# Reordering the units of a gated-linear-attention stage on three engines of an eight-core trunk kernel

## The edit

Three lists change inside a GLA unit; no operation is added, removed or resized.

- VectorE: the mask of the scores, gate product 0, states 0 and 1, gate product 1, normed output 0, state 2, normed output 1, state 3. Before: mask, states 0 and 1, gate product 0, normed 0, gate product 1, normed 1, states 2 and 3.
- TensorE: the key projection of unit j+1 is issued ahead of the second pair of state updates instead of behind it.
- GpSimd: Sb 0, 1, 2, y 0, Sb 3, sum of squares, y 1. Before: Sb 0, 1, y 0, Sb 2, y 1, Sb 3, sum of squares.

```diff
@@ pool_gla
                     e.tensor_scalar(self.Sb[g % 8], self.state[g % 2], self.dec[jg % 3][:, i:i + 1], 1.0, op0=ALU.mult,
                                     op1=ALU.mult).then_inc(s.q_S, 1)
-                    if j >= 1 and i in (1, 2):
-                        y(j - 1, i - 1)
+                    if j >= 1 and i == 2:
+                        y(j - 1, 0)
                 e.wait_ge(s.a_osq, 2 * jg + 2)
                 if jg >= 1:
                     e.wait_ge(s.p_N, jg)
                 e.tensor_tensor(self.osum, self.osq[0], self.osq[1], op=ALU.add).then_inc(s.q_os, 1)
+                if j >= 1:
+                    y(j - 1, 1)
@@ pe_gla
             if 0 < j + 1 < 16:
                 v(j + 1, 0)
+            if j < 15 and j + 1 >= 0:
+                k(j + 1)
             if j >= 0:
                 U(j, 1)
@@
             if 0 <= j + 1 < 16:
-                k(j + 1)
                 q(j + 1)
             if j >= 0:
                 O(j)
@@ dve_gla
-        def gates(j):
+        def gated(j, v2):
+            jg = 16 * b + j
+            sg = self.sg[v2]
+            e.wait_ge(s.a_gg, 2 * jg + v2 + 1)
+            e.tensor_tensor(sg[:], banks[1 if v2 == 0 else 4][:, :], sg[:], op=ALU.mult).then_inc(s.d_gg, 1)
+
+        def normed(j, v2):
             jg, h = 16 * b + j, j // NG
-            for v2 in range(2):
-                n = 2 * jg + v2
-                sg, tt = self.sg[v2], self.tt[v2]
-                e.wait_ge(s.a_gg, n + 1)
-                e.tensor_tensor(sg[:], banks[1 if v2 == 0 else 4][:, :], sg[:], op=ALU.mult).then_inc(s.d_gg, 1)
-                e.wait_ge(s.a_rsb, jg + 1)
-                if n >= 2:
-                    e.wait_ge(s.q_yg, n - 1)
-                if jg == 16 and v2 == 0:
-                    e.wait_ge(*self.stored(2, 15))
-                e.scalar_tensor_tensor(tt[:], banks[6 + v2][:, :], self.vcols[:, 2 * h + v2, 6:7], self.rsb,
-                                       op0=ALU.mult, op1=ALU.mult).then_inc(s.d_ot, 1)
+            n = 2 * jg + v2
+            e.wait_ge(s.a_rsb, jg + 1)
+            if n >= 2:
+                e.wait_ge(s.q_yg, n - 1)
+            if jg == 16 and v2 == 0:
+                e.wait_ge(*self.stored(2, 15))
+            e.scalar_tensor_tensor(self.tt[v2][:], banks[6 + v2][:, :], self.vcols[:, 2 * h + v2, 6:7], self.rsb,
+                                   op0=ALU.mult, op1=ALU.mult).then_inc(s.d_ot, 1)
@@
                 e.tensor_tensor(self.attm[jg % 2], banks[3][:, :].rearrange("p (a b) -> p a b", a=4), M4, op=ALU.mult
                                 ).then_inc(s.d_att, 1)
+                if j >= 1:
+                    gated(j - 1, 0)
                 state(j, 0)
                 state(j, 1)
                 if j >= 1:
-                    gates(j - 1)
+                    gated(j - 1, 1)
+                    normed(j - 1, 0)
                 state(j, 2)
+                if j >= 1:
+                    normed(j - 1, 1)
                 state(j, 3)
@@
-        gates(15)
+        for v2 in range(2):
+            gated(15, v2)
+            normed(15, v2)
```

## The computation

```python
def gla(q, k, v, log_a):                      # chunks of 64 tokens
    bcum = jnp.cumsum(la, axis=2)
    q_dec = qf * jnp.exp(bcum)
    k_inv = kf * jnp.exp(-bcum)
    k_end = kf * jnp.exp(b_last[:, :, None] - bcum)
    att = jnp.einsum('bnthk,bnshk->bnhts', q_dec, k_inv)
    att = jnp.where(mask, att, 0.0)
    o_intra = jnp.einsum('bnhts,bnshv->bnthv', att, vf)
    def step(state, xs):
        qd, ke, vc, bl = xs
        o = jnp.einsum('bthk,bhkv->bthv', qd, state)
        state = jnp.exp(bl)[..., None] * state + jnp.einsum('bshk,bshv->bhkv', ke, vc)
        return state, o
    ...

def odd_layer(...):
    h, gate_res = ada_modulate(x, c, norm_g, ada_w, ada_b)
    gq, gk, gv, glr, sq, sk, sv, gate = _split(h @ in_w, ODD_SIZES)
    log_a = jax.nn.log_sigmoid((glr @ gate_w + gate_b).astype(jnp.float32)) / GLA_TAU
    yc = rmsnorm(gla(...), gla_norm_g).reshape(B_, S, GLA_VW)
    yd = stick_breaking(...)
    y = jnp.concatenate([yc, yd], axis=-1) * jax.nn.silu(gate)
    return x + gate_res * (y @ out_w)
```

## The kernel as it stood

| what | value |
|---|---|
| median of 3 runs | 2330.0 us (2327.11 to 2354.74) |
| the profiled execution | 2331.81 us; span of its slowest core (core 3) 2330.3 us |
| spans of the 8 cores | 2317.8 to 2330.3 us |
| TensorE matmul busy | 2199.7 us (94%) |
| VectorE busy | 1529.2 us (66%) |
| ScalarE busy | 1166.7 us (50%) |
| GpSimd busy | 1020.1 us (44%) |
| chain that ended last | TensorE 77%, DMA 8%, VectorE 6%, issue 5% |

### Profiler output for the unedited kernel

How to read it: one execution, slowest core, us unless ns; L and a number is a source line. 1 busy time by engine, 2 the same in 40 slices (tenths; PEclk the granted TensorE clock), 3 DMA queues, 4 the chain that set the end, 5 groups by cost and what they waited for, 6 DMA issues and landing times.

```text
span 2330.3 us, 47451 instructions; the slowest of 8 cores (2317.8 to 2330.3 us)
## 1 busy us (share of the span) xinstructions
PE 2199.7 (94%) x15612; PEld 1263.6 (54%) x15612; DVE 1529.2 (66%) x1643; ACT 1166.7 (50%) x2155; POOL 1020.1 (44%) x761
## 2 busy tenths in 40 slices
PE   3699999999999999999899999898999899999997
PEld 1246744444764445666466666443566566666543
DVE  1877513567651456555698989688555598999845
ACT  2634312233431224676667666354667666667521
POOL 2510133110013312544588888422454488888800
PEclk8799999999999999999999999999999999999999
DMA  9556344857743583352577886975342378767953
GB/s 181 128 111 141 72 73 104 253 138 119 149 89 58 118 254 91 62 88 38 84 130 121 128 134 116 226 221 141 73 83 51 56 124 134 125 116 133 172 179 145
DMA packets 355259, 288.77 MB, mean 124 GB/s; under 512 B 290128, under 2 KB 306752, under 8 KB 355024
## 3 DMA queue, kind: packets, MB, share of 16 engines
q1 hardware_dynamic: 333408, 207.34, 37.8%
q0 software_dynamic: 21616, 78.39, 22.5%
HBM read 242.31 MB, written 50.33 MB: 126 GB/s over the span
## 4 chain that ended last, share of the span: by engine, by line
PE 77%; DMA 8%; DVE 6%; issue 5%; ACT 2%; POOL 2%; DVEq 0%; SPq 0%; ACTq 0%; POOLq 0%
PE bank L968 28%; PE bank L1140 13%; PE bank L1407 11%; PE bank L1393 5%; PE bank L1065 5%; PE bank L1456 5%; PE bank L1439 4%; DMA arena<-arena 3%; PE bank L1232 2%; DMA arena<-xs_scratch 1%; DMA wr<-pool_waT 1%; DMA arena<-x 1%; DVE arena L1894 1%; DVE sg L2129 1%; POOL arena L832 1%
## 5 line engine op out<-in xcount | busy, mean ns | idle before, releaser
L2207 DVE TENSOR_TENSOR_SCAN arena<-arena,bank 128x2048 f32<-128x2048 f32 (+15 forms) x256 | 604.3, 2405 | 73.6 <-ACT arena L1800 72.1
L968 PE MATMUL bank<-hT,wr 128*128 128x512 bf16 x2560 | 576.6, 380 | 10.3 <-DVE sg L2129 6.2
L832 POOL TENSOR_TENSOR arena<-arena 128x2176 bf16<-128x2176 f32 x128 | 487.8, 3811 | 143.2 <-DVE arena L2207 132.7
L1800 ACT ACTIVATE arena<-bank 128x512 f32<-128x512 f32 (+3 forms) x640 | 337.2, 537 | 206.3 <-PE bank L1439 153.0
L968 PEld LDWEIGHTS bank<-hT,wr 128*128 128x128 bf16 x2560 | 247.3, 98 | 303.9 <-issue 20.5
L1407 PE MATMUL bank<-hT,wr 128*128 128x512 bf16 x1536 | 390.3, 380 | 2.9 <-ACT tt L1830 2.4
L1140 PE MATMUL bank<-yT,ow 128*128 128x512 bf16 x1024 | 231.8, 379 | 0.0
L1439 PE MATMUL bank<-arena 128*128 128x512 bf16 (+3 forms) x640 | 218.2, 348 | 11.4 <-ACT arena L1800 11.2
L1407 PEld LDWEIGHTS bank<-hT,wr 128*128 128x128 bf16 x1536 | 144.2, 98 | 155.5 <-issue 6.2
L1140 PE MATMUL bank<-arena,wr 128*128 128x512 bf16 x896 | 206.4, 379 | 0.0
L2011 DVE SCALAR_TENSOR_TENSOR arena<-bank,abT,arena 128x512 f32<-128x512 f32 x120 | 88.5, 748 | 119.9 <-PE bank L1140 119.4
(11 more groups left out here) (187 smaller groups left out, 3154.1 us busy)
## 6 DMA issues: line engine op xcount, KB each, us to landing
wr<-odd_in_w POOLq DMA_DIRECT2D x56, 512.0 KB, 8.5
arena<-xs_scratch SPq DMA_DIRECT2D x55, 512.0 KB, 7.8
arena<-x SPq DMA_DIRECT2D x48, 512.0 KB, 8.3
wr<-even_in_w POOLq DMA_DIRECT2D x32, 512.0 KB, 9.8
y_scratch<-yT SPq DMA_DIRECT2D x64, 256.0 KB, 3.8
xs_scratch<-arena SPq DMA_DIRECT2D x32, 512.0 KB, 4.7
arena<-y_scratch SPq DMA_DIRECT2D x28, 512.0 KB, 8.3
out<-arena SPq DMA_DIRECT2D x28, 512.0 KB, 2.7
```

The costliest lines, as they stand in the source:

```text
L832: e.tensor_tensor(self.w[m % 3], self.P[m % NP][:, 1:PW + 1], self.P[m % NP][:, 0:PW], op=ALU.subtract).then_inc(s.q_w, 1)
L968: mm = e.matmul(pb[:, :], w[:, kc, :], self.hT[:, kc, tg * 512:(tg + 1) * 512], start=(kc == 0), stop=(kc == 7))
L1800: e.activation(self.P[m % NP][:, base + k0:base + k0 + w], banks[G % 3][:, 0:w], AF.Sigmoid, scale=-QS).then_inc(s.a_g, 1)
L2207: e.tensor_tensor_scan(row, row, bass.AP(one.tensor, one.offset, [[512, 128], [0, hi - lo]]), 1.0, op0=ALU.mult, op1=ALU.mult).then_inc(s. ...
```

## Measured

The kernel now needs 0.61% less time.

| | before | after |
|---|---|---|
| median time | 2330.6 us | 2319.5 us |
| ratio, 95% interval | | 0.9939 (0.9918 to 0.9960) |
| span of the slowest core | 2330.3 us | 2318.8 us |
| period of a GLA unit (median) | 13.09 us | 12.66 us |

The kernel became faster by 0.6% (0.4% to 0.8%), 11 us by the medians. The ratio compares fast runs alone, of which three of the kernel before lie near 2355 us, and therefore shows a slightly larger gain than the medians do (0.9952). The median unit lost 0.43 us; 28 of the 32 GLA units had a wait to lose, which is 12.0 us together.

What follows compares the result with a forecast made beforehand. TensorE was taken to bound the kernel in the two GLA stages, except for one wait per unit. 2330 us, less 15 (30 units x 0.5), plus 1 for units that bind, gave 2316 us, 8 times in 10 between 2310 and 2325.

Steps and rivals of the forecast that it cites:

- the hole around the state pair: TensorE's wait before the key projection: 0.1 us ahead of the pair, 0.4 behind; 30 x 0.5 = 15 us goes.
- units where something else binds: GLA units in which an operation moved back binds in turn: a loss of 1 us counted.
- That the hole goes: Gate product ends near 1034.8, before the value projection ends; the key projection follows at 1035.4 without a hole.
- The margin of the outputs: O(j) could start at 1039.15; Sb of state 2 ready near 1038.6, second normed output near 1038.75: 0.4 us left.
- the strongest way to the other side: O(j) waits for delayed state 2 and its Sb, or second normed output: 0.7 us hole replaces 0.5, giving 2336 us.
- GpSimd's second gated product: y 1 on GpSimd, later in the new order: claimed to be needed only by the next gate; no size given.

## Review

### Why the prediction was right, and what it did not see

The main cause: before the change TensorE lost 0.48 us in each of 28 GLA units, because the key projection waited for PSUM bank 1, which VectorE freed only behind the mask and two state updates, and because the state pair ahead of the projection had waited for those states too. With the three reorderings together the median unit went from 13.09 to 12.66 us, 28 x 0.43 = 12.0 us, and the kernel from 2330.6 to 2319.5 us (ratio 0.9939, 0.9918 to 0.9960).

- **Where the time is.** The forecast was that the hole around the state pair is all that the change can win: 0.5 us in each of 30 units, 15 us, less 1 us for units where something else binds. The place was right, and so was the size of the hole: before, the key projection started 2.45 us behind the start of the value projection, and 1.75 + 0.22 us of that are work, so it was 0.48 us. The number of units was wrong. The wait stands 28 times in the profile, as the first two key projections of a stage wait for no gate product and the last unit is followed by none. And something binds a little in every unit, not in a few: the query projection is through at 1036.92 and the outputs start at 1036.97, where the kernel before had no gap. That makes 28 x 0.48 = 13.4 us, less 28 x 0.05 = 1.4 us, or 12.0 us, against the forecast 14; the medians fell by 11.1 us, and no run here resolves the last 1 us.
- **That the hole goes.** With the gate product directly behind the mask and the key projection ahead of the state pair, the projection starts right at the end of the value projection (1033.24 for a start of the latter at 1031.49), and the profile shows no idle time ahead of any matmul row of the unit.
- **That no part is enough.** The forecast treated the reordering as one thing. TensorE's move alone made the kernel slower (1.0036, period 13.37 us): the projection still waits, 0.70 us, and the state pair no longer fills part of the wait. VectorE's order alone also did (1.0043, period 13.32 us): the state pair ahead of the projection now waits for the pushed-back state, 0.70 us. One removes the late release, the other the operation that stands in the way; the hole goes only with both.
- **The margin of the outputs.** The forecast had the bf16 state operand of the third chunk ready about 0.5 us, and the second normed output 0.4 us, ahead of the outputs that need them, and called these margins small. For the operand no margin was left. It ended at 1036.72 and the outputs started at 1036.97, 0.25 us later, and 0.25 us is also what it takes from the end of this operand to the outputs when they plainly wait for it (1040.60 and 1040.85, with GpSimd's old order in the changed kernel). The second normed output ended at 1036.74, and as VectorE's release of TensorE took 0.15 us before the change (1035.92 to 1036.07), it would have let the outputs start at 1036.89. So by these hand-overs it is the operand that holds the outputs back by the 0.05 us a unit. The forecast had counted neither these 0.25 us nor the 0.16 us between VectorE's end of the state and GpSimd's start. The loss stayed at 0.05 us only because GpSimd makes this operand ahead of the gated product y 0. With GpSimd's old order in the changed kernel the outputs started 0.7 us late, the period was 13.32 us and the ratio 1.0043: the new order of the two other engines with the old one of GpSimd is slower than no change at all. The prediction had named this as the strongest way to the other side, a hole of 0.7 us there and 2336 us; the hole was 0.7 us, and the ratio stands for 2341 us (2333 to 2348). The third part of the change is what prevents it.
- **What was not seen.** The prediction said of GpSimd's second gated product only that it is needed late. That its result is needed late is true, and yet one place earlier it costs the whole gain. Put ahead of the sum of squares, it starts 0.14 us behind VectorE's 1.24 us scan and takes 2.16 us instead of 1.27; the sum comes late, the norm matmul starts 0.36 us late, and the period is 13.09 us (ratio 0.9994, 0.9975 to 1.0013). With a scan over half the columns (part of the decay sums left out) the same kernel was back at 12.66 us, and the product at 1.63 us; the changed kernel itself didn't move with that half scan (12.66 us). In the change, GpSimd waits for the squares just while the scan runs, so nothing is held up. On this point the forecast was lucky: it had no term for it, and by its reasoning the other place would have been as good; that place measured no gain at all.

Two engines share something here. The Trainium skill's page "SBUF — State Buffer", section "Who interferes with whom", says that a VectorE instruction with two inputs in SBUF contends with a GpSimd instruction that reads SBUF, and that the port pair which the two share is an exclusive lock. The traces agree. The scan has both inputs in SBUF; the own 1.27 us of the second gated product, y 1, count from 0.2 us ahead of the scan's recorded end with either length of scan; and where y 1 was first (GpSimd's old order in the changed kernel) it kept 1.26 us while the scan grew from 1.25 to 1.46 us. Beside VectorE instructions that take one input from PSUM, GpSimd was not held up: in the changed kernel y 0 took its 1.27 us (1036.69 to 1037.96) while VectorE multiplied the new keys out of their bank (1037.04 to 1037.72). That it is this port, and not another thing that the two share, no run here separates.

The size of the hole could not be read from the idle column. The waits of the kernel before show 6.2 us in 28 waits for the gate product, 0.2 us each, where 0.43 us a unit was won, and TensorE's busy share of the whole span went only from 94% to 95%. Rows of matmuls overlap (the value projection's row lasts 1.91 us and the next starts 1.75 us behind its start), so an idle time shows less than is lost, and the distance between starts is the measure. The Trainium skill's page "Perfetto Trace Analysis", section "Identifying the Most-Contended Engine", says that the share of time in which matmuls are busy is not a good measure of how close a kernel is to its roofline, as instructions are pipelined. These traces agree: in one unit of the kernel before (12.98 us, from 1023.09 to 1036.07) TensorE counts as busy for 12.76 us, so that 0.22 us seem idle where 0.48 are lost, and in one of the changed kernel it counts as busy for all of 12.66 us, though 0.05 are lost. The granted clock was 1.00 in both stretches, so it has no part in the difference.

### What to carry to other kernels

When a saturated engine waits once in each period, list everything that stands between the event and the waiting instruction on both engines: the release must come early on one and nothing that waits for later work may stand ahead on the other; half of such a fix can be slower than none. Read the loss from the distances between starts, and count hand-overs between engines when a margin is worked out: here 0.15 us from VectorE to TensorE (gate product ended at 1035.92, key projection started at 1036.07), 0.15 to 0.16 us from VectorE to GpSimd, 0.25 us from GpSimd to TensorE. Count also in how many units a wait can occur at all. Before moving a GpSimd operation, look at which VectorE instruction with two SBUF inputs will run beside it.

### What the hardware showed unexpectedly

- GpSimd's 128 x 512 multiply took 1.27 us away from VectorE's scan and 2.16 us when it started just behind VectorE's 1.24 us scan, 1.63 us behind a scan of 0.72 us. The 128 x 256 scaling took 0.47 us away from the scan and 1.38 us when it started 0.36 us behind the start of a scan of 1.46 us.
- The hold works both ways: a scan that started while GpSimd's multiply ran took 1.46 us; it took 1.25 us in the changed kernel, and 1.21 us in the kernel before, where GpSimd was idle but for the scan's first 0.03 us.
